# A mixture-of-experts layer: tile outputs added onto token rows by indirect DMA, experts' first tiles fixed

**Trace summary.** The page is one execution under the profiler, slowest core; times in us unless marked ns, Lnnn a source line. Parts: engine busy times, 40 slices in busy tenths (PEclk is TensorE's granted clock), DMA queues, the critical chain, the costliest instruction groups (busy, mean ns, idle before and its releaser), DMA issues.

```text
span 1970.7 us, 28769 instructions
## 1 busy us (share of the span) xinstructions
PE 1847.0 (94%) x11276; PEld 1660.0 (84%) x11276; DVE 1409.8 (72%) x2032; ACT 1022.0 (52%) x1397; POOL 333.0 (17%) x507
## 2 busy tenths in 40 slices
PE   5999799999999999998997899997999999999994
PEld 3997687899999999998996787895788888888883
DVE  5487786556665666546486886456988898888887
ACT  4245687533121211124235787445777777777772
POOL 0084541110000000001084531100000000000002
PEclk9999799999999999999998899997999999999997
DMA  9226200124444344421230000019999999999995
GB/s 343 65 96 220 86 1 23 44 65 139 161 140 165 134 160 141 144 80 49 72 102 28 1 1 1 2 38 355 386 406 385 417 403 398 396 396 400 376 396 219
DMA packets 112438, 366.21 MB, mean 186 GB/s; under 512 B 7456, under 2 KB 65216, under 8 KB 85936
## 3 DMA queue, kind: packets, MB, share of 16 engines
q1 hardware_dynamic: 94448, 303.50, 41.1%
q0 software_dynamic: 13536, 48.39, 7.0%
q10 hardware_dynamic: 4320, 12.49, 1.6%
HBM read 349.23 MB, written 15.12 MB: 185 GB/s over the span
## 4 chain that ended last, share of the span: by engine, by line
PE 80%; DVE 8%; ACT 6%; DMA 3%; issue 2%; POOL 0%; SPq 0%; DVEq 0%; POOLq 0%; ACTq 0%
PE PS L2506 28%; PE PS L2395 26%; PE PS L2044 8%; PE PS L2450 5%; PE PS L2487 5%; PE PS L2133 3%; ACT E L932 2%; PE PS L2157 2%; PE PS L2168 2%; ACT PT L905 1%; DVE KCn L1320 1%; DVE NM L1387 1%; DMA araw<-in_w_ada_head 1%; DMA raw<-in_w_ada_head 1%; DVE SS L1303 1%
## 5 line engine op out<-in xcount | busy, mean ns | idle before, releaser
L2506 PE MATMUL PS<-H,split 128*128 128x320 f32 x2304 | 339.8, 309 | 1.2 <-DVE H L1941 1.2
L2506 PEld LDWEIGHTS PS<-H,split 128*128 128x128 f32 x2304 | 338.1, 188 | 2.8 <-DVE H L1941 1.9
L1105 ACT CAST split<-raw 128x2048 fp32r<-128x2048 f32 (+2 forms) x62 | 109.0, 1759 | 218.3 <-PE PS L2506 177.4
L1588 DVE TENSOR_TENSOR msplit<-raw,msplit 128x2048 fp32r<-128x2048 f32 x82 | 187.9, 2292 | 37.6 <-ACT msplit L1062 37.6
L1677 DVE TENSOR_TENSOR split<-raw,split 128x2048 fp32r<-128x2048 f32 (+2 forms) x62 | 131.9, 2127 | 107.5 <-ACT split L1105 107.2
L2395 PE MATMUL PS<-split,HT 128*128 128x512 f32 x816 | 197.1, 398 | 2.8 <-DVE HT L1567 2.4
L1588 DVE TENSOR_TENSOR split<-raw,split 128x2048 fp32r<-128x2048 f32 x82 | 186.6, 2289 | 17.8 <-ACT split L1062 17.8
L1062 ACT CAST msplit<-raw 128x2048 fp32r<-128x2048 f32 x82 | 157.0, 1914 | 71.9 <-PE PS L2395 57.8
L2395 PE MATMUL PS<-msplit,HT 128*128 128x512 f32 x816 | 191.1, 390 | 0.4 <-DVE msplit L1588 0.4
L2395 PEld LDWEIGHTS PS<-split,HT 128*128 128x128 f32 x816 | 152.8, 191 | 34.6 <-DVE HT L1567 2.8
L2395 PEld LDWEIGHTS PS<-msplit,HT 128*128 128x128 f32 x816 | 153.0, 188 | 32.6 <-DVE msplit L1588 0.8
(11 more groups left out here) (351 smaller groups left out, 3106.0 us busy)
## 6 DMA issues: line engine op xcount, KB each, us to landing
raw<-in_moe_w_gate SPq DMA_DIRECT2D x55, 1024.0 KB, 7.4
raw<-in_moe_w_down SPq DMA_DIRECT2D x55, 1024.0 KB, 8.2
raw<-in_moe_w_up SPq DMA_DIRECT2D x54, 1024.0 KB, 7.5
DOTW<-in_w_ada_rows POOLq DMA_DIRECT2D x56, 512.0 KB, 3.9
raw<-in_w_ada_head SPq DMA_DIRECT2D x16, 1024.0 KB, 7.1
mraw<-in_moe_w_up SPq DMA_DIRECT2D x14, 1024.0 KB, 7.3
mraw<-in_moe_w_gate SPq DMA_DIRECT2D x13, 1024.0 KB, 7.8
mraw<-in_moe_w_down SPq DMA_DIRECT2D x13, 1024.0 KB, 8.1
```

The source lines that it names most:

```text
L1105: A.copy(split[u % 2][:, 0, 0:w], src[:, 0:w]).then_inc(S["split_hi"], 1)
L1588: V.tensor_tensor(msplit[n % M_SPLIT][:, 1, :], mraw[n % M_RAW], msplit[n % M_SPLIT][:, 0, :].bitcast(f32), ALU.subtract).then_inc(S["piec ...
L2506: ins = T.matmul(PS[:, 4 * (u % 2) + 2 * c + hf, 0:HALF], W[:, w, k, c * P:(c + 1) * P], A(a, k, hf), start=(k == 0 and w == 0 and a == 0) ...
```

**Starting point.**

| what | us |
|---|---|
| median of 3 runs | 1976.39 |
| the profiled execution | 1972.72 |
| its span in the trace | 1970.7 |
| first matmul on a weight piece of the mixture | 1350.5 |
| one tile in the steady part (two such starts in the chain of waits: 1427.14, 1461.60) | 34.46 |
| busy over the whole span: TensorE | 1847.0 (94%) |
| busy: VectorE | 1409.8 (72%) |
| busy: ScalarE | 1022.0 (52%) |

**Task.**

```python
def moe_ffn(x, router_w, wg, wu, wd):
    xt = x.reshape(B * T, D)
    logits = (xt @ router_w).astype(F32)
    topv, topi = lax.top_k(logits, TOP_K)              # TOP_K = 2
    gates = jax.nn.softmax(topv, axis=-1)
    combine = jnp.sum(jax.nn.one_hot(topi, N_EXPERTS, dtype=F32) * gates[..., None], axis=1).astype(x.dtype)
    out = jnp.zeros_like(xt)
    for e in range(N_EXPERTS):                         # N_EXPERTS = 8, MOE_FF = 1024
        out = out + combine[:, e:e + 1] * swiglu(xt, wg[e], wu[e], wd[e])
    return out.reshape(B, T, D)

def trunk_layer(x, mod, lw, lam, l_init, ffn, ctx):
    shift1, scale1, gate1, shift2, scale2, gate2 = jnp.split(mod, 6, axis=-1)
    ...
    h = rmsnorm(x, lw['norm_ffn']) * (1 + scale2) + shift2
    x = x + gate2 * ffn(h)
    return x, state
```

**Change tried.** Tile e, for e of 0 to 7, now belongs to expert e and takes the first 128 of that expert's tokens; the tiles 8 to 16 take what is over, and only their owner is read from a register. Eight of the 17 tiles therefore have fixed weight addresses, and the first five pieces are loaded without a wait for the router. The output is one tensor of 640 rows and 128 spare ones: ScalarE stores the residual rows `XTM` there beside pieces 8 to 12. VectorE, no longer ScalarE, takes a tile's down product out of PSUM and multiplies it by the slot's router gate and by a row of `gate2`, which an indirect DMA gathers for each tile; GpSimd then adds the tile onto the token rows in DRAM by an indirect DMA with an addition, the next such addition only after the one before has landed. Empty slots go to the spare rows. The tables of gates and rows for the slots come from 22 more small matmuls ahead of the first piece. The store by slots, the ten gathers at the end, the 20 VectorE instructions on them and the final stores are gone.

The core of the diff, without the small tables of the slots:

```diff
@@ -130,6 +130,8 @@
 MT = EXPERTS + (TOP_K * TOK - EXPERTS) // P
 SLOTS = MT * P
+OVER = MT - EXPERTS
+Y_ROWS = TOK + P
...
@@ -538,27 +541,27 @@
                     load(n + 2 * tail + j, src[:, :, j * 256:(j + 1) * 256], TAIL_FF // P, 256)
-            sp.wait_ge(S["owners_ready"], 1)
             sp.wait_ge(S["split_lo"], LAYER_U[1] + U_FFN)
             for i, (kind, tile) in enumerate(STAGES):
-                owner = sp.value_load(ETI[0:1, tile:tile + 1], min_val=0, max_val=EXPERTS - 1)
+                if tile == EXPERTS:
+                    sp.wait_ge(S["owners_ready"], 1)
+                if tile >= EXPERTS:
+                    owner = sp.value_load(ETI[0:1, tile - EXPERTS:tile - EXPERTS + 1], min_val=0, max_val=EXPERTS - 1)
                 for j in range(4):
                     n = 4 * i + j
+                    if n == M_RAW:
+                        sp.wait_ge(rows_in[0], 16)
                     if n >= M_RAW:
                         sp.wait_ge(S["pieces_lo"], n - M_RAW + 1)
-                    elif n == 2:
-                        sp.wait_ge(rows_in[0], 16)
                     elif n == RAW_SLOTS:
                         sp.wait_ge(S["unit_used"], LAYER_U[1] + U_FFN)
+                    piece = slice(tile * 4 + j, tile * 4 + j + 1) if tile < EXPERTS else bass.ds(owner * 4 + j, 1)
                     sp.dma_start(mraw[n % M_RAW].rearrange("p (a n) -> p a n", a=1),
-                                 I["moe_w_" + kind][bass.ds(owner * 4 + j, 1)].rearrange("a p n -> p a n")).then_inc(
+                                 I["moe_w_" + kind][piece].rearrange("a p n -> p a n")).then_inc(
                         piece_ready[n % M_RAW], 16)
-            for t in range(NT):
-                sp.wait_ge(S["y_done"], t + 1)
-                dst = O["y_prompt"][0] if t == 0 else O["y_sample"][0, (t - 1) * P:t * P]
-                sp.dma_start(dst, XTM[:, t, :]).then_inc(S["y_out"], 16)
-            sp.wait_ge(S["y_out"], 16 * NT)
+            for i in range(2):
+                sp.wait_ge(outs_added[i], 16 * ((MT + 1 - i) // 2))
         @block.gpsimd
@@ -741,29 +747,32 @@
             pool.wait_ge(S["tokens_ready"], 1)
             pool.wait_ge(S["h_rows_stored"], 16 * NT)
-            for i in range(MT):
+            def gather(i):
                 if i >= 2:
                     pool.wait_ge(S["h_turned"], i - 1)
                 pool.indirect_dma_start(HIN[i % 2][:, :], None, HD,
                                         bass.IndirectOffsetOnAxis(ap=TOKI[:, i:i + 1], axis=0)).then_inc(rows_in[i % 2], 16)
-                if i == MT // 2:
-                    for v in range(2):
-                        pool.dma_start(GROW[:, v, :], MODR[1, v:v + 1].broadcast_to([P, D_MODEL])).then_inc(
-                            S["gates_in"], 16)
-
-
-            pool.wait_ge(S["gates_ready"], 1)
-            pool.wait_ge(S["piece_used"], FIRST_UNIT["up", MT - 1] + 4)
-            pool.wait_ge(S["act_mul"], MT)
-            for i in range(2):
-                pool.wait_ge(outs_stored[i], 16 * ((MT - i) // 2))
-            for t in range(NT):
-                pool.indirect_dma_start(YLOW[:, t, :], None, YS[0:(MT - 1) * P, :],
-                                        bass.IndirectOffsetOnAxis(ap=SLG[:, 0, t:t + 1], axis=0)).then_inc(y_low_in[t], 16)
-            pool.wait_ge(outs_stored[(MT - 1) % 2], 16 * ((MT + 1) // 2))
-            for t in range(NT):
-                pool.indirect_dma_start(YHIGH[:, t, :], None, YS,
-                                        bass.IndirectOffsetOnAxis(ap=SLG[:, 1, t:t + 1], axis=0)).then_inc(y_in[t], 16)
+
+            def gate_rows(i):
+                pool.indirect_dma_start(GSEL[i % 2][:, :], None, MODR.rearrange("i v n -> (i v) n"),
+                                        bass.IndirectOffsetOnAxis(ap=KIND[:, i:i + 1], axis=0)).then_inc(kind_in[i % 2], 16)
+
+            for i in range(3):
+                gather(i)
+            pool.wait_ge(S["slots_out"], 1)
+            gate_rows(0)
+            gate_rows(1)
+            pool.wait_ge(S["y_out"], 16 * NT)
+            for i in range(MT):
+                if i + 4 < MT + 1:
+                    gather(i + 3)
+                pool.wait_ge(S["down_out"], i + 1)
+                if i:
+                    pool.wait_ge(outs_added[(i - 1) % 2], 16 * ((i + 1) // 2))
+                pool.indirect_dma_start(O["y_rows"], bass.IndirectOffsetOnAxis(ap=TOKS[:, i:i + 1], axis=0),
+                                        MOUT[i % 2][:, :], None, compute_op=ALU.add).then_inc(outs_added[i % 2], 16)
+                if i + 2 < MT:
+                    gate_rows(i + 2)
@@ -1043,15 +1049,9 @@
                 A.activation(MSG[:, :].rearrange("p (b n) -> p b n", b=2), PS[:, 0:2, :], ACT.Silu).then_inc(
                     S["silu_out"], 1)
-            def down_out(tile):
-                act.wait_ge(S["piece_used"], FIRST_UNIT["down", tile] + 4)
-                if tile >= 2:
-                    act.wait_ge(outs_stored[tile % 2], 16 * (tile // 2))
-                A.copy(MOUT[tile % 2][:, :].rearrange("p (b n) -> p b n", b=2), PS[:, 4:6, :]).then_inc(S["down_out"], 1)
-
-            def out_store(tile):
-                act.wait_ge(S["down_out"], tile + 1)
-                act.dma_start(YS[tile * P:(tile + 1) * P, :], MOUT[tile % 2][:, :]).then_inc(outs_stored[tile % 2], 16)
+            def y_rows_store(t):
+                act.wait_ge(S["rows_out"], t + 1)
+                act.dma_start(O["y_rows"][t * P:(t + 1) * P, :], XTM[:, t, :]).then_inc(S["y_out"], 16)
             def piece_hi(n):
                 act.wait_ge(piece_ready[n % M_RAW], 16 * (n // M_RAW + 1))
@@ -1059,15 +1059,21 @@
                     act.wait_ge(S["piece_used"], n - M_SPLIT + 1)
                 elif n == 0:
                     act.wait_ge(S["unit_used"], LAYER_U[1] + U_FFN)
+                elif n == 2:
+                    act.wait_ge(S["h_rows_stored"], 16 * NT)
                 A.copy(msplit[n % M_SPLIT][:, 0, :], mraw[n % M_RAW]).then_inc(S["pieces_hi"], 1)
+            h_rows_store(2)
+            rows_out(2, XTM[:, 2, :])
+            piece_hi(0)
+            h_rows_store(3)
+            piece_hi(1)
+            h_rows_store(4)
             rows_out(3, XTM[:, 3, :])
-            piece_hi(0)
             rows_out(4, XTM[:, 4, :])
-            piece_hi(1)
-            ht_hi(0)
             for n in range(2, M_SPLIT):
                 piece_hi(n)
+            ht_hi(0)
             for n in range(M_UNITS + 1):
                 if n in SILU_AT:
@@ -1076,12 +1082,10 @@
                     at_hi(AT_AT[n])
                 if n and n in HT_AT:
                     ht_hi(HT_AT[n])
-                if n in OUT_AT:
-                    down_out(OUT_AT[n])
                 if n + M_SPLIT < M_UNITS:
                     piece_hi(n + M_SPLIT)
-                if n in OUT_AT:
-                    out_store(OUT_AT[n])
+                if 8 <= n < 8 + NT:
+                    y_rows_store(n - 8)
         @block.scalar
         def _(act):
...
@@ -1588,10 +1590,29 @@
                 V.tensor_tensor(msplit[n % M_SPLIT][:, 1, :], mraw[n % M_RAW],
                                 msplit[n % M_SPLIT][:, 0, :].bitcast(f32), ALU.subtract).then_inc(S["pieces_lo"], 1)
+            def out_gated(tile):
+                dve.wait_ge(S["piece_used"], FIRST_UNIT["down", tile] + 4)
+                dve.wait_ge(kind_in[tile % 2], 16 * (tile // 2 + 1))
+                if tile >= 2:
+                    dve.wait_ge(outs_added[tile % 2], 16 * (tile // 2))
+                V.scalar_tensor_tensor(out=MOUT[tile % 2][:, :].rearrange("p (b n) -> p b n", b=2), in0=PS[:, 4:6, :],
+                                       scalar=GSL[:, tile:tile + 1],
+                                       in1=GSEL[tile % 2][:, :].rearrange("p (b n) -> p b n", b=2), op0=ALU.mult,
+                                       op1=ALU.mult).then_inc(S["down_out"], 1)
+
             piece_lo(0)
+            dve.wait_ge(S["gates_ready"], 1)
+            V.tensor_copy(GSL[:, :], PS[:, 1, 96:96 + MT])
+            V.tensor_scalar(KIND[:, :], PS[:, 1, 160:160 + MT], -1.0, 3.0, ALU.mult, ALU.add)
+            V.tensor_scalar(SPARE[:, :], tokens[:, 0:1], -1.0, float(-TOK), ALU.mult, ALU.add)
+            ch.then(V.tensor_copy(TOKF[:, :], PS[:, 1, 64:64 + MT]))
+            ch.then(V.scalar_tensor_tensor(out=TOKF[:, :], in0=PS[:, 1, 128:128 + MT], scalar=SPARE[:, :], in1=TOKF[:, :],
+                                           op0=ALU.mult, op1=ALU.add))
+            V.tensor_scalar(TOKS[:, :], TOKF[:, :], SPARE[:, :], None, ALU.subtract).then_inc(S["slots_out"], 1)
+            for n in range(1, M_SPLIT - 1):
+                piece_lo(n)
             ht_lo(0)
-            for n in range(1, M_SPLIT):
-                piece_lo(n)
+            piece_lo(M_SPLIT - 1)
             for n in range(M_UNITS + 1):
                 if n in MUL_AT:
                     act_mul(MUL_AT[n])
@@ -1601,18 +1622,8 @@
                     ht_lo(HT_AT[n])
```

(111 more changed lines are left out.)

12 lines of the change are left out of this document (6 added, 6 removed).

**After the run.** Change in run time: +0.36%.

The changed kernel took 1978.15 us, the median of 20 runs (1969.43 to 1988.22). The kernel before, run as often beside it, took 1971.53 us (1966.94 to 1982.91). The ratio is 1.0036, with a 95% interval of 1.0025 to 1.0047: slower by some 7 us, where 12.5 us less had been forecast. The profiled execution took 1979.49 us, with a span of 1977.6 us.

What follows compares the result with a forecast made beforehand. TensorE was taken to bound the kernel where the change acts. Savings of 16 us (tail) and 3 (start), less 4.5 (DMA) and 2 (residual stores), gave 12.5 us off 1976.39: 1964 us, between 1951 and 1988.

Steps and rivals of the forecast that it cites:

- The tail: After the last matmul: the 24.9 us of gathers, sums and stores go, 8.5 us stand in their place, 16 us saved.
- The DMA: In the tiles: traffic rises from 395 to 426 GB/s, charged 0.3 us for each of 15 tiles, 4.5 us lost.
- VectorE: In each tile: the new product adds 1.3 us, raising VectorE's busy share from 89% to 93%, which fits; nothing charged.
- The start: At the first gather and weight piece: no sharing with the rows' stores, no router needed, so 3 us earlier.
- the 2 us charged for storing the residual rows early: Residual rows stored early: a charge of 2 us against the savings.
- The way to the other side: Slow DRAM additions delay weight pieces: 2 us for each of 16 tiles, about 1991 us; slower by over 0.3%: chance 0.18.

**Why the prediction went the wrong way.**

**The tail: nearly right.** Forecast was that about 16 us go with the last gathers, sums and stores. From the end of the last matmul to the end of the span 24.9 us became 10.3: 14.6 us saved. The new tail had been put at 8.5 us; with plain writes in place of the additions it took 8.1.

**The DMA: the direction was right, the size was not, and this is the main cause of the outcome.** The weight pieces came late. The prediction saw a tile's traffic rise from 395 to 426 GB/s and charged 0.3 us for each of 15 tiles, 4.5 us. Measured were 0.92 us for each of 13 tiles (35.38 us against 34.46), 12.0 us. The proof is in the removals. With the addition replaced by a plain write, which takes away its read of the old rows, the kernel took 1966.79 us and eleven tiles were back at 34.46 us; with gate rows gathered for only two tiles it took 1968.03 us, and all tiles but one were back.

No row gave the 0.3 us. With 409 GB/s as a ceiling, the figure named beside it, 14.7 MB take 35.9 us: 1.4 us more for each tile, 21.5 us for 15, and no gain left. Nor was 409 a ceiling: with ScalarE taking the product out of PSUM, a tile took 34.96 us, which is 420 GB/s if the additions' reads are counted (an estimate from 14.7 MB for each tile).

That an addition counts double was worked out from what it must do, and the traces bear it out: the same 20.4 MB of GpSimd's transfers took 15.2% of the engines' time with additions and 11.1% with plain writes, and the difference is worth 7.5 MB for 6.8 MB of additions. The Trainium skill, DMA: Bandwidth & Descriptors, section Rules for kernel authors, says that an accumulating DMA "reads its destination and writes it later"; these two shares agree.

**VectorE: wrong.** The step was that 1.3 us more in a tile raises it from 89% to 93%, "which fits". A busy share says nothing on lateness: the share came to 88% in the changed kernel (397.93 of 450 us) and 91% with the plain write, and yet VectorE stood on the chain that set the period. From one late load to the next, 35.38 us in one tile, this chain was the load of a gate piece (12.2 us), ScalarE's rounding of it (1.9 us) and 20.6 us of VectorE, 1.2 us of them the new product; the next load waits for a buffer that VectorE frees. The product stood on the chain in every tile, and most tiles had a second load of 8 to 10 us there. Gate pieces landed 11.8 us after their issue, where 7.5 had been (medians; down pieces stayed at 8.2). Two edits that leave a tile's transfers in place eased this loop: with a sixth buffer for the pieces the kernel took 1970.78 us, and with ScalarE and not VectorE taking the product out of PSUM 1970.02 us, by the ratios 9.3 and 9.5 us less than the changed kernel. Their tiles took 34.86 and 34.96 us on average. What the rest of the 0.9 us is stays open. Moving the token gather 5.5 us further behind the gate rows' gather changed nothing (35.33 us for each tile); moving the addition and the gate rows apart was not tried.

**The end of the tiles: no term in the prediction.** Between the last turn of gathered rows and the last matmul 11.5 us were lost: 3.6 us for an activation that came late, 2.6 us more in front of the last down product, and some 4.8 us by matmuls at a lower granted clock (0.78) around these gaps (7.55 and 7.80 us for 24 in place of 5.7, and a turn of 1.97 us in place of 1.1). The traffic is at most half of this: 9.0 us of it stayed with plain writes, and 5.7 us with gate rows for only two tiles. VectorE drains PSUM only after the last piece's low part, so TensorE stands for 5.61 us; ScalarE's copy made it 3.00, as before the change, and left 4.1 of the 11.5 us.

**The start: wrong.** The first piece was to come 3 us earlier, as loads no longer waited for the router. Counted from the router's first matmul it came 5.6 us later (44.0 us against 38.3; other kernels with the same start took 42.0 to 45.5), though the gathered rows landed earlier (32.6 us after that matmul against 33.9). The prediction counted the new matmuls of the slots' tables as nothing. They took 9.9 us, at a granted clock of 0.50, and the residual rows' turns stood behind them; with 9 of the 22 left out, the first piece started at 38.1 us. Another 1.5 us went where ScalarE rounded the third and fourth piece ahead of the turned rows (turn ended at 1348.36, its reader began at 1349.83; before, 1348.16 and 1348.19). Up to the fourth tile 3.6 us came back, in which the 2 us charged for storing the residual rows early did not show; that the pieces already loaded gave them was not tested.

**The sum.** In the two profiled runs 14.6 us were saved at the tail, and 2.0 at the start, 12.0 in the tiles and 11.5 at their end lost: 10.9 us slower from the router on. The stages ahead of it, which the change leaves alone, ran 3.9 us shorter in that one run; the medians differ by 6.6 us. The steps that failed are the charge for the full DMA engines with VectorE's product held to be free, 4.5 us where 12.0 were lost, the end of the tiles, at nothing where 11.5 were lost, and the tables ahead of the first piece, at nothing where they turned a gain of 3 us into a loss. The way to the other side that the prediction named, pieces late by the additions, is the way it went, at 0.9 us for a tile and not 2. Its price was added wrongly: 32 us lost and 19 saved make 1989 us, not 1991.

**How to read it beforehand.** A DMA share of 1.00 stood in the profile of before and said little on what more traffic would cost. The Trainium skill, Perfetto Trace Analysis, section Identifying the Most-Contended Engine, warns that the DMA engines' occupancy misleads and points to the utilization of HBM in its place. The trace agrees on the occupancy: the share was 1.01 at 399 GB/s, 1.02 at 406, and 1.01 at the plain write's 409. Here the throughput alone did not tell either, with 398 GB/s before, where TensorE never waited, and 399 after. Who waits for whom did.

**What to carry to other kernels.**

Where TensorE and the DMA engines are both full, price added traffic as a delay of the loads that TensorE lives on: ask how long a load may take from the release of its buffer, and who releases it. Work added to the engine that releases buffers counts there, whatever its busy share. An addition by DMA cost about two plain transfers here. Small matmuls at the start of a stage cost what they take at the clock granted there (0.50 here), and everything queued behind them on the same engine waits too.

**What the runs showed of the hardware.**

The ten small products of one table (20 matmul records of 128x17) took 4.42 us at a granted clock of 0.50. The issue of an indirect addition kept GpSimd for 3.40 us (median), and that of a plain indirect write of the same rows for 2.77 us. Half a megabyte for each tile, 4% of its counted traffic, decided between a period of 34.46 us, in which TensorE was busy without a break, and one of 35.4 us.
